# First projection with B and C weights apart, constants ahead of block 1, squares added ahead of TensorE's sum, blocks 36 and 119 in two pieces

## The chip, the cores and the metric

The kernel runs on the eight cores of one Trainium2 chip. Each core runs the same program on its own rows; no core waits for another. The time is that of the slowest core, in microseconds of the device. The engines of a core are TensorE (PE in the profile, its weight loads PEld), VectorE (DVE), ScalarE (ACT), GpSimd (POOL) and SyncE (SP), which issues most of the DMAs.

## The reference, cut to what matters

One inference step of a decoder with two layers: a Mamba-2 mixer (layer 0) and a chunked gMLP mixer (layer 1), each followed by a squared-ReLU MLP. Four cores hold the four chunks of a prompt of 512 rows, four hold two single-token samples each. What the change touches is the mixer of layer 0, the first MLP and the end of the second:

```python
proj = h @ w_in                      # z, x, B, C and dt
xbc = silu(conv(x, B, C))            # 4 taps
y, h_final = ssd_scan(xs, dt, A, Bm, Cm, h0)
y = (y + xs * d_skip) * silu(z)
yg = y in 8 groups of 256
yg = yg * rsqrt(mean(yg * yg) + eps) # per group
x = x + (yg * norm_g) @ w_out
x = x + square(relu(rmsnorm(x) @ w_up)) @ w_down
```

## The kernel before

All products that need full precision are made from split operands: a weight block of 128 x 2048 numbers is copied to a rounded high part (ScalarE, L1049, in `prepare`), the low part is the rest (VectorE, L1326, same function name; L1334 for half a block), and TensorE does three matmuls, high x high, high x low and low x high. There are 120 blocks. SP loads them in order into 11 raw buffers (L500) and waits, before it refills one, until both parts of the block that was in it are made. The high and low parts have three buffers (a fourth later), so ScalarE also waits until TensorE has used the block that stood there (`used`).

Blocks 0 to 31 are the weights of the Mamba mixer: for each of eight groups g one block "bc" (128 columns B, 128 columns C), one "x" and one "z", and pieces "o" of the output projection between. Blocks 32 to 63 are the first MLP, 64 to 87 the gMLP mixer, 88 to 119 the second MLP. In an MLP the up blocks of column c + 1 come ahead of the two down blocks of column c; block 36 is the first half of down 0, block 119 the last block of all.

The start: ScalarE and VectorE normalise the rows, TensorE turns them into eight tiles of features in PSUM (L634), ScalarE copies each to its high part (L1072) and VectorE makes the low part (L1352). `first_unit` then computes the B columns of group 0. Block 0 is loaded in two pieces, by feature tiles (0 to 3, 4 to 7, B and C columns side by side). The low part of the first piece is made by VectorE after feature tile 0, that of the second by GpSimd (L545), and the high part of the second by ScalarE between features. Among these products stand the step products (`step_products`, for dt). ScalarE copies their result (L1076) after it has prepared blocks 1 and 2, and TensorE turns that copy by tokens (L652, `time_steps`).

The loop over groups: in turn g TensorE does B, C, x, x and z of group g (`project`), and between these the scan of group g - 1 in four steps. `scan_4(g - 2)`, after the B unit of turn g, sums the squares of the gated y over the 256 channels with a matmul against ones (L784, two matmuls of 128 x 128 in float32, each recorded as two passes). The squares come from ScalarE (`y_squares`, L1140) at the end of turn g - 1. On VectorE a turn is: conv taps, scan inputs, states, and between these the low parts of blocks (`prepare_next`); two of them close each turn from 1 to 6:

```python
for g in range(GROUPS):
    taps(g, 0)
    ...
    prepare_next()
    if g and g < GROUPS - 1:
        prepare_next()
```

On ScalarE a turn ends with the gate's activation of z (L1182), a block, `silu`, a block, `y_squares(g - 1)`; the next one begins with `tap0` (L1108).

In the MLP `a_low` (L1616) makes the low part of the turned activations, which the down products need; for column 0 it stands behind the low part of block 36. The last products (`accumulate_last`) run over blocks 118 and 119 twice, first for columns 0 to 511, then for 512 to 1023, so that the first half of the output can be added, squared (L1303) and multiplied by the last gain (L1602) while the second is computed.

`HALVED` names the blocks whose low part VectorE makes in two pieces with a wait for each, `POOL_LOWS` those whose low part GpSimd makes.

Of the kernel before, what the change touches and what calls it, by code (L numbers as in the profile page):

```python
# [47 lines left out]
DT_EARLY = 3  # L48
HI_PLACE = 5
# [107 lines left out]
POOL_LOWS = (B_MLP0 + 1, B_CM + 1, B_MLP1 + 1)  # L157

HALVED = (o_block(2, 1), B_MLP0, B_MLP0 + 2)


def program(nc):
# [25 lines left out]
    with ctx:  # L188
# [148 lines left out]
        def aT(src, c):  # L337
# [6 lines left out]
        first_landed, first_done = sem("first_landed"), sem("first_done")  # L344
# [24 lines left out]
            sem("st_mm"), sem("hprev_done"), sem("st_mul"), sem("st_add"), [sem("st_stored0"), sem("st_stored1")])  # L369
        y_mm, y1_done, yz_done, ysq_done, rms_mm = sem("y_mm"), sem("y1_done"), sem("yz_done"), sem("ysq_done"), sem("rms_mm")  # L370
# [99 lines left out]
        def _(sp):  # L470
# [9 lines left out]
            sp.dma_start(raw(1), w_in_blocks[1]).then_inc(w_landed[1], 16)  # L480
            for dst, src in ((mask[:, :], mask_in), (tokmask[:, 0, :], tokmask_in), (sel[:, 0, :], sel_in), (cstate[:, :, :, :], cstate_in),
                             (rows[:, 0, :], rows_in[0].partition_broadcast(P)), (cnext[:, :, :, :], cnext_in)):
                sp.dma_start(dst, src).then_inc(const_landed, 16)  # L483
            for b in range(2, BLOCKS):
                slot, before = raw_slot(b)
                if before is not None:
                    sp.wait_ge(hi_done, highs(before))
                    low_made(sp, before)
                    if before == 0:
                        sp.wait_ge(first_done, 2)  # L490
# [9 lines left out]
                sp.dma_start(raw(b), w_in_blocks[b]).then_inc(w_landed[slot], 16)  # L500
# [8 lines left out]
        def _(pool):  # L509
# [5 lines left out]
            def mask_a(g):  # L515

                for i in range(2):
# [25 lines left out]
              .then_inc(wdt_lo_done, 1)  # L543
            pool.wait_ge(first_done, 1)
            nc.gpsimd.tensor_tensor(low(0)[:, HB // 2:], raw(0)[:, HB // 2:], high(0)[:, HB // 2:].bitcast(F32),  # L545
                                    ALU.subtract).then_inc(first_done, 1)
# [41 lines left out]
            pool.wait_ge(pool_lo_done, 1)  # L588
# [15 lines left out]
        def _(pe):  # L604
# [6 lines left out]
            def weights(b, k):  # L611
                return [w.rearrange("p (k n) -> p k n", k=k) for w in (high(b), low(b))]

# [61 lines left out]
            def first_unit():  # L675

                block_ready(0)
                w_hi0, w_lo0 = weights(0, KT)
                out = ps[:, unit_bank(0, 0), :]
                for k in range(KT):  # L680
                    if k == KT // 2:
                        pe.wait_ge(first_done, 1)
                    pe.wait_ge(h_lo_done, k + 1)
                    pe.matmul(out, w_hi0[:, k, 0:P], h_hi[:, k, :], start=k == 0, stop=False)
                    pe.matmul(out, w_hi0[:, k, 0:P], h_lo[:, k, :], start=False, stop=False)
                    if k < KT // 2:
                        pe.matmul(out, w_lo0[:, k, 0:P], h_hi[:, k, :], start=False, stop=False)

                pe.wait_ge(wdt_lo_done, 1)
                pe.wait_ge(cleared, 1)  # L690
                step_products(0, DT_EARLY)
                pe.wait_ge(first_done, 2)
                for k in range(KT // 2, KT):
                    mm = pe.matmul(out, w_lo0[:, k, 0:P], h_hi[:, k, :], start=False, stop=k == KT - 1)
                mm.then_inc(unit_done, 1)

            def project(g, i):
# [5 lines left out]
                w = weights(b, KT)  # L703
                hs = (h_hi, h_lo)
                for k in range(KT):
# [3 lines left out]
                    elif i == 1:  # L709

                        t0 = MAIN - 4
                        pe.matmul(ps[:, bank, 0:2 * (TS - t0)].rearrange("p (a t) -> p a t", a=2), w[0][:, k, P:2 * P],  # L712
                                  h[:, :, k, t0:TS], start=k == 0, stop=False)
                        mm = pe.matmul(ps[:, bank, 0:TS - t0], w[1][:, k, P:2 * P], h[:, 0, k, t0:TS],  # L714
# [60 lines left out]
            def scan_4(g):  # L775

                pe.wait_ge(ysq_done, g + 1)
# [5 lines left out]
                for i in range(2):  # L783
                    mm = pe.matmul(rms_at(g), ones[:, :], y_sq[:, i, :], start=i == 0, stop=i == 1)  # L784
                mm.then_inc(rms_mm, 1)

            def accumulate(b, left, tile, first=False):

                block_ready(b)
                w = weights(b, 2)  # L790
                for k in range(2):
                    for half in range(2):
# [61 lines left out]
            for g in range(GROUPS):  # L854
                for i in range(5):
# [4 lines left out]
                    if g == 0:  # L860
                        if i == 0:
                            step_products(DT_EARLY, KT).then_inc(dt_mm, 1)
                        elif i == 1:
# [58 lines left out]
            def down_last(b, j, norm):  # L922
                pe.wait_ge(a_lo_done, j + 1)
                accumulate_last(b, (aT(h_hi, j), aT(h_lo, j)), 0, norm)
# [108 lines left out]
        def _(act_e):  # L1033
            split = [0]

            def prepare(end):

                for b in range(split[0], min(end + 1, BLOCKS)):
                    if b == WHOLE:
                        continue  # L1040
                    landed(act_e, b)
                    before = split_buffer(b)[1]
# [31 lines left out]
            prepare(2)  # L1074
# [3 lines left out]
            nc.scalar.activation(rows[:, 0, R_A:R_A + HEADS], rows[:, 0, R_A:R_A + HEADS], ACT.Exp).then_inc(dt_act, 1)  # L1078

# [236 lines left out]
        def _(dve):  # L1316
            split = [0]

            def prepare(end):

                for b in range(split[0], min(end + 1, BLOCKS)):
                    if b in POOL_LOWS or b == WHOLE:
                        continue
                    dve.wait_ge(hi_done, highs(b))
                    cols = slice(0, HB // 2 if b == 0 else HB)
# [29 lines left out]
            prepare(2)  # L1355
# [9 lines left out]
            nc.vector.memset(tapped[:, :, 1], 0.0).then_inc(tap_sum, 1)  # L1365

# [153 lines left out]

            for g in range(GROUPS):
                taps(g, 0)
# [36 lines left out]

            prepare(o_block(3, 1))  # L1560
# [22 lines left out]
            def add_products(n, last):  # L1583

                prepare(last + 1)
                for half in range(2):
# [11 lines left out]
                    else:  # L1598
# [213 lines left out]
```

## Time and profile before

| what | us |
|---|---|
| median of 3 runs (lowest, highest) | 542.22 (540.02, 542.96) |
| the profiled execution's own time | 541.35 |
| its span, the slowest core (core 5) | 539.6 |
| spans of the other cores | 536.9 to 537.8 |
| TensorE, VectorE, ScalarE, GpSimd busy, core 5 | 519.0, 446.9, 395.4, 58.0 |

The page shows the slowest core. Busy time is the time in which an engine had an instruction; its share of the span is an average over stages that have different limits. A timeline row gives start, duration, engine, line, operation, result and operands, and in square brackets how long the engine stood before it and what released it. Several instructions of one kind are merged to one row with their count. The granted clock is the share of 2.4 GHz that TensorE got.

### The profile page before, as it was taken

The numbers are of one execution on the slowest core, as the hardware profiler recorded it, in microseconds if no ns is written. First come the engines' busy times: TensorE is split into PE (matmuls) and PEld (weight loads), VectorE is DVE, ScalarE is ACT, GpSimd is POOL, SyncE is SP. The second block draws the span as 40 slices with busy tenths as digits, with TensorE's granted clock in tenths as the row PEclk, the third lists the DMA queues.
The fourth block names the chain that finished last, engine by engine and source line by source line (L and its number), as shares of the span: only waits on it lengthen the run. The fifth ranks groups of instructions, "written<-read, shape, count | busy, mean of one in ns | idle before, by whom it ended". The sixth has DMA issues, their size and how long they took to land.

```text
span 539.6 us, 7224 instructions; the slowest of 8 cores (536.9 to 539.6 us)
## 1 busy us (share of the span) xinstructions
PE 519.0 (96%) x2700; PEld 432.8 (80%) x2700; DVE 446.9 (83%) x559; ACT 395.4 (73%) x454; POOL 58.0 (11%) x68
## 2 busy tenths in 40 slices
PE   3999999999999999999999999999999999999995
PEld 3778888888888888988668888887788887888873
DVE  2658889898989988889779888878899869888884
ACT  5657658575747586668698887879997689688872
POOL 2301201010101020201125000030000030000000
PEclk9989999999999999999999999999999999999998
DMA  8896434353545364618896999999999999999961
GB/s 207 309 338 220 155 118 157 117 157 118 155 160 193 109 197 183 222 71 278 256 341 233 312 335 344 338 341 341 336 338 338 346 347 336 347 326 343 349 258 39
DMA packets 21507, 134.97 MB, mean 250 GB/s; under 512 B 3072, under 2 KB 3904, under 8 KB 6240
## 3 DMA queue, kind: packets, MB, share of 16 engines
q1 hardware_dynamic: 19584, 129.53, 71.3%
q0 software_dynamic: 1888, 4.98, 2.9%
q8 instruction: 22, 0.36, 0.3%
q14 instruction: 13, 0.11, 0.1%
HBM read 131.65 MB, written 2.79 MB: 249 GB/s over the span
## 4 chain that ended last, share of the span: by engine, by line
PE 78%; ACT 8%; DMA 6%; issue 3%; DVE 2%; SPq 2%; ACTq 0%
PE ps L608 64%; DMA w_raw<-w_blocks 6%; ACT w_hi L1049 3%; PE ps L740 2%; PE ps L712 2%; DVE w_lo L1326 2%; PE ps L749 2%; ACT h L1049 2%; PE ps L915 1%; PE ps L768 1%; PE ps L771 1%; SPq L483 1%; PE ps L784 1%; PE ps L730 1%; PE ps L714 1%
## 5 line engine op out<-in xcount | busy, mean ns | idle before, releaser
L1326 DVE TENSOR_TENSOR w_lo<-w_raw,w_hi 128x2048 fp32r<-128x2048 f32 (+1 forms) x81 | 183.2, 2280 | 33.2 <-ACT w_hi L1049 32.6
L608 PE MATMUL ps<-w_hi,h 128*128 128x512 f32 (+1 forms) x656 | 198.1, 376 | 3.0 <-DVE h L1616 1.5
L1049 ACT ACTIVATE w_hi<-w_raw 128x2048 fp32r<-128x2048 f32 (+1 forms) x83 | 156.4, 1897 | 9.5 <-DMA w_raw<-w_blocks 5.7
L608 PEld LDWEIGHTS ps<-w_hi,h 128*128 128x128 f32 x656 | 119.6, 188 | 26.2 <-DVE h L1616 2.4
L608 PE MATMUL ps<-w_lo,h 128*128 128x512 f32 (+1 forms) x328 | 121.1, 369 | 0.0
L608 PE MATMUL ps<-h,w_hi 128*128 128x512 f32 x368 | 116.1, 397 | 0.0
L608 PEld LDWEIGHTS ps<-h,w_hi 128*128 128x128 f32 x368 | 68.8, 190 | 13.7
L608 PE MATMUL ps<-h,w_lo 128*128 128x512 f32 x184 | 72.4, 393 | 0.0
L608 PEld LDWEIGHTS ps<-w_lo,h 128*128 128x128 f32 x328 | 61.9, 189 | 9.4
L608 PE MATMUL ps<-h 128*128 128x512 f32 x264 | 64.6, 392 | 0.1
L608 PEld LDWEIGHTS ps<-h 128*128 128x128 f32 x264 | 49.3, 188 | 11.2 <-issue 0.5
L1414 DVE SCALAR_TENSOR_TENSOR arena<-ps,feat_sb,arena 128x511 f32<-128x511 f32 (+2 forms) x72 | 53.7, 746 | 1.7
L1326 DVE TENSOR_TENSOR h<-w_raw,h 128x2048 fp32r<-128x2048 f32 x18 | 41.1, 2286 | 2.2 <-ACT h L1049 2.2
L608 PEld LDWEIGHTS ps<-h,w_lo 128*128 128x128 f32 x184 | 34.9, 190 | 7.5
L1049 ACT ACTIVATE h<-w_raw 128x2048 fp32r<-128x2048 f32 x20 | 38.2, 1908 | 0.6 <-PE ps L608 0.4
L1108 ACT ACTIVATE arena<-ps,feat_sb 128x512 f32<-128x512 f32 x24 | 18.6, 777 | 22.3 <-PE ps L608 22.3
L1229 ACT ACTIVATE h<-ps 128x512 fp32r<-128x512 f32 x20 | 12.0, 599 | 26.0 <-PE ps L915 26.0
L1326 DVE TENSOR_TENSOR w_lo<-arena,w_hi 128x2048 fp32r<-128x2048 f32 x11 | 25.0, 2288 | 5.1 <-ACT w_hi L1049 5.1
L1049 ACT ACTIVATE w_hi<-arena 128x2048 fp32r<-128x2048 f32 x13 | 24.7, 1909 | 1.9 <-PE ps L608 1.9
L1182 ACT ACTIVATE arena<-ps 128x256 f32<-128x256 f32 x8 | 3.1, 384 | 26.6 <-PE ps L608 26.6
L556 POOL DMA_DIRECT2D arena<-hstate x8 | 4.6, 576 | 131.7 <-DVE arena L1470 131.7
L1616 DVE TENSOR_TENSOR h<-ps,h 128x512 fp32r<-128x512 f32 x20 | 13.7, 687 | 4.0 <-ACT h L1229 4.0
(223 smaller groups left out, 679.3 us busy)
## 6 DMA issues: line engine op xcount, KB each, us to landing
w_raw<-w_blocks SPq DMA_DIRECT2D x102, 1024.0 KB, 15.8
arena<-w_blocks SPq DMA_DIRECT2D x17, 1024.0 KB, 14.2
arena<-hstate POOLq DMA_DIRECT2D x8, 256.0 KB, 3.0
st_out<-arena POOLq DMA_DIRECT2D x8, 256.0 KB, 3.0
arena<-x_in SPq DMA_DIRECT2D x3, 512.0 KB, 5.5
w_raw<-w_blocks SPq DMA_DIRECT2D x2, 512.0 KB, 11.5
x<-x_in SPq DMA_DIRECT2D x1, 512.0 KB, 8.4
arena<-wmix POOLq DMA_DIRECT2D x1, 512.0 KB, 10.7
```

The costliest lines, as they stand in the source:

```text
L483: sp.dma_start(dst, src).then_inc(const_landed, 16)
L608: mm = pe.matmul(out, left[a], right[b], start=first and n == 0, stop=last and n == 2)
L712: pe.matmul(ps[:, bank, 0:2 * (TS - t0)].rearrange("p (a t) -> p a t", a=2), w[0][:, k, P:2 * P], h[:, :, k, t0:TS], start=k == 0, stop=False)
L714: mm = pe.matmul(ps[:, bank, 0:TS - t0], w[1][:, k, P:2 * P], h[:, 0, k, t0:TS], start=False, stop=k == KT - 1)
L740: mm = pe.transpose(ps[:, bank, c * CH:(c + 1) * CH], a[:, n, c * CH:(c + 1) * CH], ident[:, :])
L749: pe.matmul(ps[:, B_BTR, GD:2 * GD], b_tok[:, c, :], xdt[:, c, :], start=c == 0, stop=c == NC - 2)
L1049: nc.scalar.activation(high(b)[:, cols], raw(b)[:, cols], ACT.Copy).then_inc(hi_done, 1)
L1108: nc.scalar.activation(act_tile(g, i), src, ACT.Identity, bias=feat[:, c0 + 4:c0 + 5], scale=feat[:, c0 + 3:c0 + 4]).then_inc(tap0_done, 1)
L1229: nc.scalar.activation(aT(h_hi, j), ps[:, turned(j), :].rearrange("p (k t) -> p k t", t=CH), ACT.Copy)\
L1326: nc.vector.tensor_tensor(low(b)[:, cols], raw(b)[:, cols], high(b)[:, cols].bitcast(F32), ALU.subtract).then_inc(lo_done, 1)
L1414: nc.vector.scalar_tensor_tensor(out=dst, in0=src, scalar=feat[:, c0 + tap:c0 + tap + 1], in1=dst, op0=ALU.mult, op1=ALU.add).then_inc(tap ...
L1616: nc.vector.tensor_tensor(aT(h_lo, j), ps[:, turned(j), :].rearrange("p (k t) -> p k t", t=CH), aT(h_hi, j).bitcast(F32), ALU.subtract).th ...
```

## The change

1. Block 0 and the other "bc" blocks hold B for all eight feature tiles in their first half and C in the second. `first_unit` needs only the first half of block 0: it starts on the high part, does the step products between, and the products with the low part last. Both low halves of block 0 are made by GpSimd, the high part of the second half by ScalarE after the eight features. The six loads of constants are issued ahead of block 1 instead of behind it, and block 2 is prepared after the step products' copy (ScalarE) and after the work on the conv state (VectorE).
2. For groups 0 to 6 VectorE adds the two halves of the squares, and TensorE sums the one result with one matmul instead of two. The addition for group g - 2 is the first thing in turn g, that for group 6 follows the loop. Group 7 stays as it was.
3. Block 36 joins `HALVED`, and `a_low` of column 0 stands between its halves.
4. Block 119 is loaded and split in two pieces. The last products run over 118 and 119 once, feature tile by feature tile, both halves of the columns in each; the multiplications by the last gain follow both additions.

The diff, cut:

```diff
-POOL_LOWS = (B_MLP0 + 1, B_CM + 1, B_MLP1 + 1)
-HALVED = (o_block(2, 1), B_MLP0, B_MLP0 + 2)
+POOL_LOWS = (0, B_MLP0 + 1, B_CM + 1, B_MLP1 + 1)
+HALVED = (o_block(2, 1), B_MLP0, B_MLP0 + 2, B_MLP0 + 4)
...
-            sp.dma_start(raw(1), w_in_blocks[1]).then_inc(w_landed[1], 16)
             for dst, src in ((mask[:, :], mask_in), (tokmask[:, 0, :], tokmask_in), (sel[:, 0, :], sel_in), (cstate[:, :, :, :], cstate_in),
                              (rows[:, 0, :], rows_in[0].partition_broadcast(P)), (cnext[:, :, :, :], cnext_in)):
                 sp.dma_start(dst, src).then_inc(const_landed, 16)
+            sp.dma_start(raw(1), w_in_blocks[1]).then_inc(w_landed[1], 16)
...
+            pool.wait_ge(hi_done, 1)
+            nc.gpsimd.tensor_tensor(low(0)[:, 0:HB // 2], raw(0)[:, 0:HB // 2], high(0)[:, 0:HB // 2].bitcast(F32),
+                                    ALU.subtract).then_inc(first_low, 1)
             pool.wait_ge(first_done, 1)
...
             def first_unit():
-                block_ready(0)
-                w_hi0, w_lo0 = weights(0, KT)
+                pe.wait_ge(hi_done, 1)
+                w_hi0, w_lo0 = halves_of(0, 0)
                 out = ps[:, unit_bank(0, 0), :]
                 for k in range(KT):
-                    if k == KT // 2:
-                        pe.wait_ge(first_done, 1)
                     pe.wait_ge(h_lo_done, k + 1)
...
+                    pe.matmul(out, w_hi0[:, k, :], h_hi[:, k, :], start=k == 0, stop=False)
+                    pe.matmul(out, w_hi0[:, k, :], h_lo[:, k, :], start=False, stop=False)
+                    if k == B_DECAY:
+                        pe.wait_ge(wdt_lo_done, 1)
+                        pe.wait_ge(cleared, 1)
+                    if k >= B_DECAY:
+                        mm = step_products(0 if k == B_DECAY else k, k + 1)
+                mm.then_inc(dt_mm, 1)
+                pe.wait_ge(first_low, 1)
+                for k in range(KT):
+                    mm = pe.matmul(out, w_lo0[:, k, :], h_hi[:, k, :], start=False, stop=k == KT - 1)
                 mm.then_inc(unit_done, 1)
...
             def scan_4(g):
-                pe.wait_ge(ysq_done, g + 1)
+                if g < GROUPS - 1:
+                    pe.wait_ge(y_summed, g + 1)
+                else:
+                    pe.wait_ge(ysq_done, g + 1)
...
-                for i in range(2):
-                    mm = pe.matmul(rms_at(g), ones[:, :], y_sq[:, i, :], start=i == 0, stop=i == 1)
+                last = 0 if g < GROUPS - 1 else 1
+                for i in range(last + 1):
+                    mm = pe.matmul(rms_at(g), ones[:, :], y_sq[:, i, :], start=i == 0, stop=i == last)
                 mm.then_inc(rms_mm, 1)
...
+            def accumulate_end(b, left):
+                for j in range(2):
+                    w = weights(b + j, 2)
+                    for k in range(2):
+                        if j == 0 and k == 0 or j == 1 and k == 1:
+                            block_ready(b + j)
+                        elif j:
+                            pe.wait_ge(last_low, 1)
+                        for half in range(2):
+                            mm = three(ps[:, ACC + half, :], [t[:, 2 * j + k, :] for t in left],
+                                       [p[:, k, half * 512:(half + 1) * 512] for p in w], False, j == 1 and k == 1)
+                            if j == 1 and k == 1 and half == 0:
+                                mm.then_inc(acc_half, 1)
+                    mm.then_inc(w_used, 1)
...
-                if k == HI_PLACE:
-                    act_e.wait_ge(first_landed, 16)
-                    nc.scalar.activation(high(0)[:, HB // 2:], raw(0)[:, HB // 2:], ACT.Copy).then_inc(first_done, 1)
...
-            prepare(2)
+            act_e.wait_ge(first_landed, 16)
+            nc.scalar.activation(high(0)[:, HB // 2:], raw(0)[:, HB // 2:], ACT.Copy).then_inc(first_done, 1)
+            prepare(1)
             act_e.wait_ge(dt_mm, 1)
             nc.scalar.activation(dt_rows[:, 0, :], ps[0:2 * HEADS, B_DECAY, :], ACT.Copy).then_inc(dt_copied, 1)
...
+            prepare(2)
...
+            def sum_squares(g):
+                dve.wait_ge(ysq_done, g + 1)
+                nc.vector.tensor_tensor(y_sq[:, 0, :], y_sq[:, 0, :], y_sq[:, 1, :], ALU.add).then_inc(y_summed, 1)
+
             for g in range(GROUPS):
+                if g > 1:
+                    sum_squares(g - 2)
                 taps(g, 0)
...
+            prepare(o_block(2, 0))
+            sum_squares(GROUPS - 2)
             prepare(o_block(3, 1))
...
                 for c in range(FC):
-                    if c:
+                    if c == 1 and n == 0:
+                        prepare(base + 3)
+                        prepare_half(base + 4, 0)
+                        a_low(0)
+                        prepare_half(base + 4, 1)
+                    elif c:
```

Left out: the two loads and the two splits of block 119, the slices that go with the new layout of the "bc" blocks, and the order of the last gains. `prepare(o_block(2, 0))` after the loop finds its blocks done in the last turn.

## Rows read from the trace of the kernel before

**Rows 1.** The page: span, busy time by engine, GB/s in 40 slices

```profile
span 539.6 us, 7224 instructions; the slowest of 8 cores (536.9 to 539.6 us)
...
PE 519.0 (96%) x2700; PEld 432.8 (80%) x2700; DVE 446.9 (83%) x559; ACT 395.4 (73%) x454; POOL 58.0 (11%) x68
...
GB/s 207 309 338 220 155 118 157 117 157 118 155 160 193 109 197 183 222 71 278 256 341 233 312 335 344 338 341 341 336 338 338 346 347 336 347 326 343 349 258 39
```

**Rows 2.** Spans and granted clocks of the cores

```profile
core 5: 539.6 us, clock 0.994
...
core 7: 537.8 us, clock 0.996
```

**Rows 3.** Timeline of core 5, first projection

```profile
15.52 2.42 ACT L1072 ACTIVATE h<-ps,feat_sb 128x512 fp32r<-128x512 f32 x4
15.65 1.61 DVE L1326 TENSOR_TENSOR w_lo<-w_raw,w_hi 128x1024 fp32r<-128x1024 f32 x1
...
17.19 4.69 DVE L1352 SCALAR_TENSOR_TENSOR h<-ps,feat_sb,h 128x512 fp32r<-128x512 f32 x7
...
17.32 0.50 PE L684 MATMUL ps<-h,w_hi 128*128 128x512 f32 x1 [1.11 <-DVE w_lo L1326]
...
27.07 0.28 PE L712 MATMUL ps<-h,w_hi 128*128 128x264 f32 x1
...
27.59 1.92 ACT L1049 ACTIVATE w_hi<-w_raw 128x2048 fp32r<-128x2048 f32 x1 [5.17 <-DMA w_raw<-w_blocks]
...
30.03 1.08 PE L652 MATMUL ps<-arena 64*128 64x32 f32 x8 [0.99 <-ACT arena L1076]
```

**Rows 4.** Windows: busy time, then granted clock, DMA share, GB/s

```profile
core 5: us, PE busy (x) PEld busy (x) DVE busy (x) ACT busy (x) POOL busy (x), PEclk, DMA share, GB/s
31.00:36.00 5.00, 5.00 (x16) 3.94 (x16) 4.38 (x13) 1.76 (x5) 0.00 (x0) 0.66 1.01 341
281.00:284.00 3.00, 1.72 (x8) 1.13 (x7) 3.00 (x4) 3.00 (x2) 0.00 (x0) 1.00 0.96 350
```

**Rows 5.** Timeline of core 5, ends of loop turns

```profile
75.68 0.38 ACT L1182 ACTIVATE arena<-ps 128x256 f32<-128x256 f32 x1 [3.41 <-PE ps L608]
...
77.90 4.61 DVE L1326 TENSOR_TENSOR w_lo<-w_raw,w_hi 128x2048 fp32r<-128x2048 f32 x2 [1.18 <-ACT w_hi L1049]
...
80.09 0.40 ACT L1140 ACTIVATE arena<-arena 128x256 f32<-128x256 f32 x1
...
80.95 0.61 PE L784 MATMUL ps<-arena,ones 128*128 128x128 f32 x4
...
81.32 0.48 PE L730 MATMUL ps<-yT_hi,ones 128*128 128x512 f32 x1
...
221.83 4.61 DVE L1326 TENSOR_TENSOR w_lo<-w_raw,w_hi 128x2048 fp32r<-128x2048 f32 x2 [1.17 <-ACT w_hi L1049]
...
224.89 0.61 PE L784 MATMUL ps<-arena,ones 128*128 128x128 f32 x4
...
247.75 4.49 DVE L1326 TENSOR_TENSOR w_lo<-w_raw,w_hi 128x2048 fp32r<-128x2048 f32 x2
...
249.33 0.61 PE L784 MATMUL ps<-arena,ones 128*128 128x128 f32 x4
```

**Rows 6.** Timeline of core 5, ahead of block 36's products

```profile
283.00 2.28 DVE L1326 TENSOR_TENSOR w_lo<-w_raw,w_hi 128x2048 fp32r<-128x2048 f32 x1
...
283.02 0.50 PE L608 MATMUL ps<-w_hi,h 128*128 128x512 f32 x1 [1.28 <-DVE h L1616]
```

**Rows 7.** Timeline of core 5, the last products

```profile
529.22 0.50 PE L608 MATMUL ps<-w_hi,h 128*128 128x512 f32 x1 [0.70 <-DVE w_lo L1326]
...
531.62 0.63 ACT L1303 ACTIVATE arena<-x 128x512 f32<-128x512 f32 x1 [4.70 <-DVE x L1595]
```

**Rows 8.** Timeline of core 5, two other additions on VectorE

```profile
53.49 0.26 DVE L1551 TENSOR_TENSOR arena<-arena 128x96 f32<-128x96 f32 x1
...
61.47 0.42 DVE L1442 TENSOR_TENSOR arena<-arena 128x256 f32<-128x256 f32 x1
```

More of the change, by code:

```diff
@@ L612, in weights, with halves_of @@
                 return [w.rearrange("p (k n) -> p k n", k=k) for w in (high(b), low(b))]
+            def halves_of(b, part):
+                cols = slice(part * HB // 2, (part + 1) * HB // 2)
+                return [w[:, cols].rearrange("p (k n) -> p k n", k=KT) for w in (high(b), low(b))]
             def block_ready(b):
@@ L1040, in prepare @@
                         continue
+                    before = split_buffer(b)[1]
+                    if b == BLOCKS - 1:
+                        act_e.wait_ge(last_landed, 16)
+                        used(act_e, before)
+                        nc.scalar.activation(high(b)[:, 0:HB // 2], raw(b)[:, 0:HB // 2], ACT.Copy).then_inc(last_high, 1)
+                        landed(act_e, b)
+                        nc.scalar.activation(high(b)[:, HB // 2:], raw(b)[:, HB // 2:], ACT.Copy).then_inc(hi_done, 1)
+                        continue
                     landed(act_e, b)
-                    before = split_buffer(b)[1]
                     if before is not None:
@@ L1323, in prepare @@
                         continue
+                    if b == BLOCKS - 1:
+                        dve.wait_ge(last_high, 1)
+                        nc.vector.tensor_tensor(low(b)[:, 0:HB // 2], raw(b)[:, 0:HB // 2], high(b)[:, 0:HB // 2].bitcast(F32),
+                                                ALU.subtract).then_inc(last_low, 1)
+                        dve.wait_ge(hi_done, highs(b))
+                        nc.vector.tensor_tensor(low(b)[:, HB // 2:], raw(b)[:, HB // 2:], high(b)[:, HB // 2:].bitcast(F32),
+                                                ALU.subtract).then_inc(lo_done, 1)
+                        continue
                     dve.wait_ge(hi_done, highs(b))
-                    cols = slice(0, HB // 2 if b == 0 else HB)
+                    cols = slice(0, HB)
                     nc.vector.tensor_tensor(low(b)[:, cols], raw(b)[:, cols], high(b)[:, cols].bitcast(F32),
@@ L1597, in add_products @@
                         low_features(n, half)
-                    else:
-                        cols = slice(half * 512, (half + 1) * 512)
-                        dve.wait_ge(x_added, 2 * n + half + 1)
-                        dve.wait_ge(gfin_landed, 16)
-                        nc.vector.tensor_tensor(y_tile[:, 0, cols], x[:, cols], gfin[:, 0, cols], ALU.mult).then_inc(gained, 1)
+                for half in range(2 if n == 3 else 0):
+                    cols = slice(half * 512, (half + 1) * 512)
+                    dve.wait_ge(x_added, 2 * n + half + 1)
+                    dve.wait_ge(gfin_landed, 16)
+                    nc.vector.tensor_tensor(y_tile[:, 0, cols], x[:, cols], gfin[:, 0, cols], ALU.mult).then_inc(gained, 1)
             def norm(n, third):
@@ L1721 @@
         if kind == "bc":
-            blocks.append(tiles(np.concatenate([w_in[:, b0:b0 + N], w_in[:, b0 + GROUPS * N:b0 + GROUPS * N + N]], axis=1)))
+            blocks.append(np.concatenate([tiles(w_in[:, b0:b0 + N]), tiles(w_in[:, b0 + GROUPS * N:b0 + GROUPS * N + N])], axis=1))
         elif kind == "x":
```

49 lines of the change are left out of this document (23 added, 26 removed).

## The prediction, made before the changed kernel was run

> **What bounds the kernel now.** Start with the page: the matmul row fills 96% of a span of 539.6 us [rows 1]. So TensorE is the path nearly everywhere, and an edit is priced by one question: does TensorE do less, does it wait less, or does it wait where it did not? The cores come next [rows 2]. Core 5, the profiled one, is the slowest at 539.6 us, core 7 is next at 537.8. What sets core 5 apart is seen in the timeline of the first projection [rows 3]: ScalarE waited 5.17 us for block 2 until 27.59, the copy of the step products stood behind that, TensorE stood for 0.99 us until 30.03 and did eight tiny matmuls there. Its granted clock then averaged 0.66 from 31 to 36 us [rows 4]: half of full speed, 1.2 for 2.4 GHz, for part of the time, 5 x 0.34 = 1.7 us lost. 0.99 + 1.7 = 2.7 us of core 5 is that one event, so a core without it stands at about 537, and core 7's 537.8 is the one to beat. The execution took 541.35 us, so 1.75 lies around its span; the median of the three runs shown, 542.22, is 0.87 above it. I make the sum on core 7's 537.8 with durations from core 5, which runs the same program.
>
> Then the places where an edit touches a queue: the end of each group of the scan, where the new addition stands on VectorE [rows 5], the start of block 36 [rows 6] and the end of the kernel [rows 7].
>
> **First projection.** Today TensorE waits 1.11 us until 17.32 for the low parts of half of block 0 [rows 3]. That subtraction (1.61 us on VectorE from 15.65) also delays seven of the eight low parts of the features, which run 17.19 to 21.88. From there TensorE has 22 matmuls of 512 columns to do before the C part begins at 27.07: 5.19 us, 0.236 each. After the change GpSimd makes these low parts too (in time: they are read only after the last step product), so VectorE goes on as soon as ScalarE has copied feature tile 1, near 16.2 (second start of the four copies from 15.52, 0.60 each), and the fourth low part is ready at 16.2 + 3 x 0.67 = 18.2. TensorE then has 34 matmuls with nothing to wait for: 18.2 + 34 x 0.236 = 26.2. Gain 0.85 us, on every core; bounds 0 and 1.11, the whole wait. The step products also end some 2 us earlier than the C part begins, so their copy no longer stands behind block 2: core 5's event goes, which takes its 2.7 us and makes it a core like the others.
>
> The constants move ahead of block 1 on SP's queue, so block 1 lands later. No byte is added ahead of block 2, so block 1 lands by 27.59 at the latest; at the 338 GB/s of the slice from 27 us [rows 1] its megabyte takes 3.1 us, so 24.5 is my estimate. ScalarE's copy (1.92 us, the row at 27.59) and VectorE's subtraction (2.28, [rows 6]) bring it to 28.7. TensorE wants it after the C part (26.2 + 1.97 = 28.2; today it runs from 27.07 to 30.03 - 0.99) and eight small matmuls of 1.08 us, at 29.3. Free, by half a microsecond. At the late bound it costs 27.6 + 4.2 - 29.3 = 2.5 us (a rival below). GpSimd's second subtraction ends later than today's, so the refill of block 0's buffer and the first state load start later; both are wanted tens of microseconds on. Price 0.
>
> **Squares added ahead of the sum.** This removes half of four matmul passes per group: 80.95 to 81.32 is 0.37 us, so 0.19 for each of seven groups [rows 5]. What it adds is a wait, and the place matters. The addition for group g stands at the top of loop turn g + 2 on VectorE, behind the two block subtractions that close turn g + 1. TensorE asks for it after the next B unit. In the first such group the squares are there at 80.49 (80.09 + 0.40), TensorE begins its sum at 80.95, but VectorE is in its two subtractions until 77.90 + 4.61 = 82.51. In the last one that has this pattern it is 221.83 + 4.61 = 226.44 against 224.89: 1.55 us late, as in the first (1.56). So the pattern holds for six groups, 0 to 5 (the first and the last of them are in [rows 5]).
>
> Could VectorE be earlier once TensorE is later? No: its first subtraction waits for ScalarE's copy of that block, which follows the gate's activation at 75.68, which waits for TensorE's z unit. Both sides hang on the same z unit, so the lag repeats in each turn. The addition itself, 128 x 128, lies between a 128 x 96 (0.26) and a 128 x 256 (0.42) [rows 8]; nearest the first, 0.28. It ends at 82.8, TensorE starts at about 82.8 in place of 80.95, 1.85 later, less 0.19: 1.65 us per group, bounds 1.55 and 1.8. Six make 9.9 us. Queued behind TensorE's wait are the decay sums and the transposes of the next scan, then everything.
>
> Group 6 stands after the loop, behind one subtraction of a pair: 247.75 + 2.25 + 0.28 = 250.3 against 249.33: 0.95 late, less 0.19, 0.8 us. Group 7 keeps its two matmuls. The seven additions cost VectorE 2 us beside TensorE's waits, nothing more. Sum of this part: +10.7, bounds 9.9 and 11.6.
>
> **Block 36 in two pieces.** TensorE waits 1.28 us until 283.02 for the low part of the turned activations, which VectorE makes after all of block 36 [rows 6]. With half of block 36 behind it, that comes 1.14 us earlier. But VectorE's next subtraction, block 37 from 283.00 to 285.28, is not moved, and TensorE, twelve matmuls later, would have wanted it at 283.02 + 12 x 0.236 = 285.85. So at most 0.5 us stays; and from there to the end the queues move 312 to 349 GB/s from 297 us on [rows 1], so blocks can't come earlier on all cores. I take 0.3; bounds 0 and 0.5.
>
> **Block 119 and the end.** TensorE waits 0.70 us until 529.22 for block 119's low parts [rows 7]. With all of block 118 done first and 119 in halves there is work until the first half is ready, so this goes. In exchange the first half of the columns is closed 3 matmuls before the end, 0.7 us, where today it is 12: the first square on ScalarE at 531.62 moves next to the second, and I charge 0.25 us for the part of it that no longer hides. Gain 0.45; bounds 0.7 and -0.2.
>
> **Sum.** -0.85 + 10.7 - 0.3 - 0.45 = +9.1 on a core without the event: 537.8 + 9.1 = 546.9, with 1.75 around it 548.6 us, 1.2% above the median.
>
> **The clock.** TensorE's wait of 1.28 us at 281.7 left the granted clock at 1.00 [rows 4], with dense matmuls on both sides; the drop in core 5 came after 0.99 us of standing followed by tiny matmuls. The new waits, 1.8 us, stand between dense stretches but are longer than any that the trace shows in the loop. I take no drop. The Trainium skill, "TensorE: Matmul & The Clock Gate", section "HAM oscillation", speaks against the change here: a kernel whose engine waits in every tile can fall to half rate in every tile. By that rule each of the six waits would cost another 1.7 us, and the sum would be 558.8 us; no row here shows a wait of this length.
>
> **Rivals.**
> 1. Faster. The wait does not arise, because VectorE has the second subtraction behind it when TensorE asks: it decides at 1.8 us of lag in each group. Then the sums give 7 x 0.19 = 1.3 us and the whole is 537.8 - 0.85 - 1.3 - 0.3 - 0.45 = 534.9, with 1.75 around it 536.7 us. For it speaks only that VectorE stands still for 1.18 us ahead of the pair [rows 5], a time that would do if ScalarE's copy came earlier; against it, that the copy hangs on the z unit. Chance 0.06.
> 2. The clock drops after some of the new waits: 1.7 us each. One on the slowest core gives 550.3, two 552.0, all six 558.8. For it: the waits are longer than those that passed. Against it: the dense work around them. Chance 0.13.
> 3. The constants hold up block 1 to 27.59: TensorE loses 2.5 us ahead of the x unit, as core 5 does now, perhaps with the clock: 551.1 to 552.8. Against it: the constants are small. Chance 0.06.
> 4. The waits are partly made up elsewhere, half of them staying: 543.3 us. Chance 0.03.
>
> **How the numbers follow.** The forecast, 548.6 us, has 0.72; its own bounds, all terms at one end, make 547.1 and 551.4. To hold 8 in 10 the range takes in rival 3 and one or two drops of rival 2 above, and half a microsecond below for the spread of single runs (three lie within 2.9 us): 546.5 to 552.5. About 0.5% is what a measurement of this kernel can tell from no change, so 539.5 to 544.9 counts as the same: 0.03 for rival 4 and, out of the forecast's 0.72, 0.01 for mixtures with it; faster 0.06; slower 0.90.
>
> **What would show it.** In the changed kernel TensorE's waits should list the group sum (the matmul of ones and squares) behind VectorE's addition, six times some 1.8 us and once 0.95; turns of the loop should be 1.65 us longer; VectorE's pair of subtractions should still start about 2.2 us after the gate's activation. The C part should begin near 26.2 on core 5, no wait for the copied step products should stand, and no core should be 2 us above the rest for a drop at 31 us. The wait ahead of block 36's products should shrink and a smaller one ahead of block 37's appear; the wait of 0.70 at the end should be gone. I am wrong if the sum finds its squares added in time, or if the clock row shows half speed in the loop.

## The result and the profile after

| | before | changed |
|---|---|---|
| median, us | 541.97 (540.02 to 542.96) | 552.98 (550.89 to 553.61) |
| profiled execution, us | 541.35 | 553.61 |
| its slowest span, us | 539.6 (core 5) | 551.8 (core 6) |
| its fastest span, us | 536.9 (cores 4, 6) | 545.8 (core 4) |

The ratio is 1.0195, interval 1.0177 to 1.0213: slower, as forecast, but 0.5 us above the range that ended at 552.5. Medians and ratios here and below are of the executions in which both dies ran near full clock; the others, 564 to 609 us long, are left out. The table already says where to look. The fastest cores lost 8.9 us, the slowest 12.2; the ends of the kernel before lay 2.7 us apart (536.9 and 539.6), and now 6.0 lie between them:

```profile
core 0: 546.0 us, clock 0.998
core 1: 549.4 us, clock 0.997
...
core 4: 545.8 us, clock 0.998
...
core 6: 551.8 us, clock 0.995
core 7: 545.9 us, clock 0.999
```

**What all cores share.** TensorE's waits in the changed kernel, core 0, begin with the sum of squares behind VectorE's addition (us in total, times, longest). All eight cores have this same row:

```profile
engine line waited for: us in total, times, longest us
PE ps L796 <- DVE arena L1571: 10.8, 7, 1.7
PE ps L644 <- DVE arena L1392: 7.5, 2, 6.9
PE ps L613 <- DVE w_lo L1373: 1.0, 2, 0.5
PE ps L613 <- DVE h L1672: 0.4, 2, 0.2
```

The timeline of core 0 at the first of them answers to the end of turn in [rows 5]. VectorE is in its two subtractions until 74.47 + 4.62 = 79.09, though the squares are there at 77.07; its addition comes behind, and TensorE stands for 1.67 us:

```profile
74.47 4.62 DVE L1373 TENSOR_TENSOR w_lo<-w_raw,w_hi 128x2048 fp32r<-128x2048 f32 x2 [1.17 <-ACT w_hi L1088]
...
76.66 0.41 ACT L1179 ACTIVATE arena<-arena 128x256 f32<-128x256 f32 x1
...
77.29 0.39 PE L613 MATMUL ps<-h,w_lo 128*128 128x512 f32 x1
...
79.01 0.28 DVE L1571 TENSOR_TENSOR arena<-arena 128x128 f32<-128x128 f32 x1
...
79.35 0.49 PE L796 MATMUL ps<-arena,ones 128*128 128x128 f32 x2 [1.67 <-DVE arena L1571]
...
79.59 0.48 PE L738 MATMUL ps<-yT_hi,ones 128*128 128x512 f32 x1
```

From the last product of the B unit to the first of the next scan is 79.59 - 77.29 = 2.30 us. The same place on core 0 of the kernel before:

```profile
78.16 0.40 PE L608 MATMUL ps<-h,w_lo 128*128 128x512 f32 x1
78.39 0.61 PE L784 MATMUL ps<-arena,ones 128*128 128x128 f32 x4
78.75 0.48 PE L730 MATMUL ps<-yT_hi,ones 128*128 128x512 f32 x1
```

That is 0.59, so 1.71 more; the six groups have 2.29 or 2.30 for 0.59 or 0.60, group 6 has 1.43 for 0.60. 6 x 1.70 + 0.83 = 11.0 us on core 0.

**What the slowest core has besides.** Core 6 has one wait more, 2.3 us near the end (cores 1, 2, 3 and 5 have it at 0.3 to 1.5 us, cores 0, 4 and 7 not at all). In its timeline ScalarE waits for block 118 until 531.82; the activation of the last column and its square stand behind that copy, and TensorE's transposes behind the square:

```profile
531.82 1.92 ACT L1088 ACTIVATE h<-w_raw 128x2048 fp32r<-128x2048 f32 x1 [1.53 <-DMA w_raw<-w_blocks]
...
533.64 0.67 ACT L1287 ACTIVATE arena<-ps,rstd 128x512 f32<-128x512 f32 x1
...
534.34 0.63 ACT L1292 ACTIVATE arena<-arena 128x512 f32<-128x512 f32 x1
535.02 0.66 PE L944 MATMUL ps<-ident,arena 128*128 128x128 f32 x4 [2.29 <-ACT arena L1292]
```

Then the granted clock falls. The windows of core 6 (busy time of five engines, granted clock, DMA share, GB/s) show TensorE standing for most of the stretch ahead of the fall, then half of full speed, 1.2 for 2.4 GHz:

```profile
533.00:536.00 3.00, 0.98 (x7) 0.90 (x8) 2.23 (x1) 2.22 (x4) 0.00 (x0) 1.00 0.09 38
536.00:539.40 3.40, 3.40 (x10) 2.66 (x9) 2.86 (x4) 2.29 (x4) 0.00 (x0) 0.50 0.02 5
```

Against core 0, core 6 is 1.1 us late by the last sum of squares (its first projection began later), loses 3.1 between there and the last transposes (2.29 of it in the wait shown) and 1.6 at half clock: 5.8 us. Core 1, at 549.4, is late in another way: its C part begins at 29.30 where core 0's begins at 26.23, and its input rows landed later too (ScalarE takes up the last of them at 12.84 us, on core 0 at 10.72); behind the last sum of squares it loses only 0.25 us to core 0 on the way to the last transposes. The half clock does not follow from the wait alone: in a second profile of the changed kernel (below) core 6 stands for 2.42 us at the same place and keeps a granted clock of 1.00 from 536.0 to 539.4, while core 4 stands for 1.87 and falls to 0.52 (534.4 to 537.8). Why one falls and the other does not stays open.

### The profile page after: what moved, and what is told of

The parts are those of the page before. It is cut to its first block, busy times and chain, and to the rows that moved or that the text cites. A ratio compares the mean times of both kernels' runs of the same rounds, so it can differ in the third digit from the quotient of the medians.

```text
span 551.8 us, 7206 instructions; the slowest of 8 cores (545.8 to 551.8 us)
## 1 busy us (share of the span) xinstructions
PE 520.7 (94%) x2686; PEld 431.3 (78%) x2686; DVE 447.2 (81%) x567; ACT 396.4 (72%) x455; POOL 60.5 (11%) x69
## 4 chain that ended last, share of the span: by engine, by line
PE 71%; ACT 12%; DVE 8%; DMA 5%; issue 3%; SPq 0%; ACTq 0%
PE ps L613 56%; ACT w_hi L1088 7%; DVE w_lo L1373 5%; DMA w_raw<-w_blocks 4%; PE ps L720 2%; PE ps L748 2%; DMA x<-x_in 2%; PE ps L757 2%; ACT h L1088 1%; PE ps L944 1%; PE ps L776 1%; PE ps L779 1%; PE ps L796 1%; PE ps L722 1%; PE ps L738 1%
## 5 line engine op out<-in xcount | busy, mean ns | idle before, releaser
L1373 DVE TENSOR_TENSOR w_lo<-w_raw,w_hi 128x2048 fp32r<-128x2048 f32 x79 | 179.4, 2288 | 32.0 <-ACT w_hi L1088 31.7
L1088 ACT ACTIVATE w_hi<-w_raw 128x2048 fp32r<-128x2048 f32 (+1 forms) x82 | 154.5, 1896 | 9.9 <-DMA w_raw<-w_blocks 6.2
L1373 DVE TENSOR_TENSOR w_lo<-arena,w_hi 128x2048 fp32r<-128x2048 f32 x10 | 22.7, 2286 | 2.7 <-ACT w_hi L1088 2.7
L1221 ACT ACTIVATE arena<-ps 128x256 f32<-128x256 f32 x8 | 3.1, 384 | 24.9 <-PE ps L613 24.9
L520 POOL TENSOR_TENSOR yT_hi<-mask_sb,arena 128x512 fp32r<-128x512 f32 x8 | 9.4, 1173 | 74.2 <-PE ps L749 58.0
```

What stands on the lines that cost most here:

```text
L520: nc.gpsimd.tensor_tensor(a_masked[i], mask[:, :].unsqueeze(1).broadcast_to([P, HPG, CH]), a_parts[:, i, HPG * g:HPG * g + HPG].unsqueeze( ...
L1088: nc.scalar.activation(high(b)[:, cols], raw(b)[:, cols], ACT.Copy).then_inc(hi_done, 1)
L1373: nc.vector.tensor_tensor(low(b)[:, cols], raw(b)[:, cols], high(b)[:, cols].bitcast(F32), ALU.subtract).then_inc(lo_done, 1)
```

## The experiments

The experiments were measured in three sets, some quarter of an hour apart and the third on another chip. The kernel before had a median of 545.51, 541.62 and 540.74 us in them; so each ratio is to the kernel before of its own set.

**The squares undone.**

```diff
-                if g > 1:
-                    sum_squares(g - 2)
...
-                last = 0 if g < GROUPS - 1 else 1
-                for i in range(last + 1):
+                for i in range(2):
```

> The changed kernel with the squares summed as before (two matmuls, no addition on VectorE); the other three parts stay. The trace of the changed kernel has six waits of 1.66 us and one of 0.79 at the sum of squares on every core, 10.75 us, and saves about 1.2 us of matmuls; so every core should lose 9.5 us: undisturbed cores 545.9 - 9.5 = 536.4 us. Theory: the slowest core's extra 5 to 6 us (core 6: a wait of 2.28 us at 532.7 us behind a late block 118, then half clock) has nothing to do with the squares, so the slowest core stays 3 to 6 us above the fastest, and the time is 541.5 to 544. Rival: the waits in the scan also bring about the late blocks at the end; then the slowest core is within 2 us of the fastest and the time is 538 to 540.

545.39 us, 0.9982 (0.9961 to 1.0003) of the kernel before: over the 541.5 to 544 expected, in a set whose kernel before is 3.5 us longer as well. The waits at the sums are gone, but the slowest core stands 4.0 to 8.7 us above the fastest, where the theory had 3 to 6 and the rival at most 2. In the profile:

```profile
core 5: 543.8 us, clock 0.998
core 6: 535.2 us, clock 0.997
```

The fastest core is 1.4 us under the fastest that the kernel before had in this set (536.6). The slowest core is at 541 to 544 us by the run, that of the kernel before at 542 to 545. In the profile seven of the eight cores wait 1.1 to 2.4 us for the last square: late weights come without the added squares as well, and the rival falls. How much of the other three parts' gain reaches the slowest core is not shown, as the interval of the ratio holds all of the 1.4 us (0.9974) and none of it.

**The squares alone, on the kernel before.** The edit is the change's own lines for the squares.

> The kernel before with the squares' addition alone. Theory: the waits come from this part alone, 6 x 1.66 + 0.79 less 1.2 saved, so every core is 9.5 us longer: undisturbed cores 536.9 + 9.5 = 546.4 us, the time 541.97 + 9.5 = 551.5. If the end of the changed kernel (block 119 in pieces, the new order of the last products) or its start makes the blocks late, the slowest core here stands no more above the rest than in the kernel before (about 3 us); if the squares do it, 5 us or more and the time is 553.

555.92 us, 1.0195 (1.0147 to 1.0242), 10.4 us over its set's kernel before and over the 551.5 to 553 expected; each core has the row "10.8, 7, 1.7". With the run above: the loss is all in this part. The expectation's test by the slowest core decides nothing: it stands 4.8 to 8.1 us above the fastest, but so it does in the kernel before of this set (4.4 to 8.7). Its old start also kept the event at 30 us, on core 7: a wait of 1.2 us for the copied step products, then

```profile
32.20:35.60 3.40, 3.40 (x9) 2.66 (x9) 3.26 (x11) 0.81 (x2) 0.00 (x0) 0.50 0.96 330
```

**The addition on GpSimd.**

```diff
-                    sum_squares(g - 2)
...
+                    pool.wait_ge(ysq_done, g)
+                    nc.gpsimd.tensor_tensor(y_sq[:, 0, :], y_sq[:, 0, :], y_sq[:, 1, :], ALU.add).then_inc(y_summed, 1)
```

> The changed kernel with the addition of the squares on GpSimd, at the end of its turn of the loop, where nothing is queued ahead of it but a stored state. Theory: the wait came only from the two block subtractions ahead of the addition on VectorE; GpSimd (0.73 us for 128x256 in this trace, so about 0.4 for 128x128) has the sum at about 80.49 + 0.4 = 80.9, when TensorE asks (80.95): the seven waits go, at most 0.2 us each is left, and the undisturbed cores are at 545.9 - 10.75 = 535.2, 536.5 at most; time 541 to 543. Rival: TensorE has another reason to wait there (the squares of ScalarE themselves late); then the waits stay near 1.66 us and the time at 553.

555.44 us, 1.018 (1.0133 to 1.0228): the expectation missed, though the rival's reason is not it either. Core 6, second of the sums:

```profile
104.48 4.61 DVE L1375 TENSOR_TENSOR w_lo<-w_raw,w_hi 128x2048 fp32r<-128x2048 f32 x2 [1.17 <-ACT w_hi L1090]
...
107.15 2.25 POOL L570 TENSOR_TENSOR arena<-arena 128x128 f32<-128x128 f32 x1 [3.00 <-ACT arena L1181]
...
109.45 0.49 PE L798 MATMUL ps<-arena,ones 128*128 128x128 f32 x2 [1.77 <-POOL arena L570]
```

GpSimd begins as soon as the squares are there (107.07) and ends at 109.40, 0.31 us after VectorE's second subtraction (109.09). That repeats in the six groups; the seventh, beside another place of the subtraction, takes 1.65. GpSimd was free and yet did not finish ahead of VectorE: the queue was taken away, the wait stayed.

**The last square ahead of block 118's copy.**

```diff
-                    prepare(b + (AHEAD if c else 2))
+                    if n == 0 or c < FC - 1:
+                        prepare(b + (AHEAD if c else 2))
+                    else:
+                        prepare(b + 2)
```

> The changed kernel with one order changed on ScalarE: in the last column of the second MLP the activation and its square come ahead of the copy of block 118, not behind it. Theory: on the slow cores the wait of TensorE at 532 us (0.3 to 2.3 us) is for that square, which stands behind a copy that waits for block 118's transfer; with the square first that wait goes and at most 0.9 us comes back at block 118 itself, so the slowest core falls by 1.5 to 3.5 us and the time is 549.5 to 551.5; undisturbed cores stay at 545.9. Rival: the late block itself is the limit, and TensorE waits for its low part just as long: 553, with the wait under block 118's products.

553.98 us, 1.0159 (1.0116 to 1.0202), over the 549.5 to 551.5 expected and near the rival's 553. No core waits for the last square any more, but core 7 now waits 1.0 us for block 118's low part and up to 1.6 for the low part of the turned activations, which VectorE makes behind it. On that core the rival is right: the block itself is late. What the order alone is worth stays open: the changed kernel itself is not in this set, and its ratios of the two others (1.0195, 1.0167) lie inside this interval.

**The addition between the two subtractions.**

```diff
-                if g > 1:
-                    sum_squares(g - 2)
...
+                if g == GROUPS - 1:
+                    sum_squares(g - 1)
                 prepare_next()
                 if g and g < GROUPS - 1:
+                    sum_squares(g - 1)
                     prepare_next()
```

> The changed kernel with VectorE's addition of the squares moved from the top of the next turn to between the two block subtractions that close the turn (in the last turn ahead of its one). Theory: the 10.75 us are nothing but the place in VectorE's queue. The first subtraction ends at 80.2, the squares are there at 80.49, so the sum is ready at 80.8 and TensorE asks at 80.95: all seven waits go, and every core loses 10.75 us: undisturbed cores 545.9 - 10.75 = 535.2; the second subtraction is 0.6 us later in each turn, which VectorE's 0.7 us of idle time in the next turn covers. Rival: that delay isn't covered and comes back as waits of up to 0.6 us a turn, 3.6 us in all: 538.8 on undisturbed cores.

540.90 us, 0.9981 (0.9961 to 1.0001); the fastest core of each run is at 533.8 to 534.4, about 1 us under the 535.2 expected, and the rival's 538.8 is out. VectorE waits 0.33 us for the squares between its subtractions, and TensorE finds the sum ready (core 0):

```profile
75.10 2.29 DVE L1373 TENSOR_TENSOR w_lo<-w_raw,w_hi 128x2048 fp32r<-128x2048 f32 x1 [1.17 <-ACT w_hi L1088]
...
77.72 0.29 DVE L1571 TENSOR_TENSOR arena<-arena 128x128 f32<-128x128 f32 x1 [0.33 <-ACT arena L1179]
77.92 0.39 PE L613 MATMUL ps<-h,w_lo 128*128 128x512 f32 x1
77.93 2.28 DVE L1373 TENSOR_TENSOR w_lo<-w_raw,w_hi 128x2048 fp32r<-128x2048 f32 x1
78.14 0.41 PE L796 MATMUL ps<-arena,ones 128*128 128x128 f32 x2
78.31 0.48 PE L738 MATMUL ps<-yT_hi,ones 128*128 128x512 f32 x1
```

78.31 - 77.92 = 0.39 us, 0.20 less than in the kernel before. The later second subtraction costs nothing in the turns (29.27 us from one sum to the next in the long ones, the sum aside, in both), and 0.5 us once, behind the last. The same operation in another place of the same queue, on a core that nothing else holds up: 11 us lost, or 1 gained.

**The changed kernel again.**

> The changed kernel once more, beside the kernel before on one chip, for the other runs of this set to stand against. On undisturbed cores 545.9 us, as in its first profile. Theory: the slowest core is set by how fast the weights arrive in the last 250 us, so its excess over the fastest core is 3 to 6 us here as in the kernel before, and the ratio of the times is 1.017 to 1.021. Rival: the changed end makes it worse than in the kernel before: ratio 1.022 or more.

550.94 us, 1.0167 (1.0124 to 1.0209); the fastest core at 545.6, the slowest at 550.8 in the profile and 548.2 to 549.8 in the other three runs. The slowest core's excess is 2.2 to 5.2 us and varies by the run, a little under what the theory expected; the rival, a changed end that makes it worse, falls. This set alone would have been inside the range.

**Fewer weights.** Both kernels with 3 of 120 MB not loaded:

```diff
-                sp.dma_start(raw(b), w_in_blocks[b]).then_inc(w_landed[slot], 16)
+                loaded = HB // 4 if b in (60, 61, 62, 63) else HB
+                sp.dma_start(raw(b)[:, 0:loaded], w_in_blocks[b, :, 0:loaded]).then_inc(w_landed[slot], 16)
```

> The changed kernel with three quarters of the loads of blocks 60 to 63 left out (3 MB of 120; the products of those blocks use what stood in the buffers, so the output isn't the reference's). 3 MB at 340 GB/s are 9 us of lead for every later block. Theory: the slowest core's 5 us over the others are late weights alone. With 9 us of lead no block from 64 to 119 is late, all cores end within 2 us of the fastest at 545.9, and the time is 547.5 to 549.5, where the forecast had it. Rival: the excess has another cause (the clock, or the order of the last products); then it stays, and the time is 552 or more.

> The kernel before with the same three quarters of the loads of blocks 60 to 63 left out. Theory: the same late weights set its slowest core in most runs; with 9 us more of lead all cores end within 1 us of 537, but for one that has the event at 30 us (2.7 us): 538.5 to 541, and against the changed kernel with the same loads left out the difference is 9 us, the sum of the forecast for an undisturbed core. Rival: the kernel before isn't held up by its weights: no change, 542 to 546 by the chip.

549.03 us (548.92 to 549.07) for the changed kernel and 539.65 (539.13 to 542.93) for the one before: 9.4 us between them. The cores of the changed kernel fall together, no arithmetic left out but 3 MB of loads:

```profile
core 0: 546.5 us, clock 0.996
...
core 3: 547.3 us, clock 0.998
...
core 6: 546.3 us, clock 0.998
```

This is the run that settles it. The slowest core is 4.5 us under that of the changed kernel's first profile, and four runs agree within 0.15 us where the full kernel's spread over 2.7. From the last sum of squares to the last transposes all eight cores take 261.4 to 261.5 us, where the full kernel's took 261.4 to 264.6, and none waits for the last square. The 1.0 us that is left between the cores is there by the last sum of squares (269.5 to 270.5): it comes from the start, which the loads left out do not touch. Both expectations hold, 9 us and 9.4.

**The good place, fewer weights.**

> The changed kernel with the addition between the two subtractions, and with three quarters of the loads of blocks 60 to 63 left out as in the two runs before (the products of those blocks use what stood in the buffers). With no late weights the sums of the parts should show whole: the changed kernel so loaded took 549.03 us; TensorE's time at the seven sums falls by 11.0 (six times 2.30 to 0.60, once 1.43 to 0.60) and by 0.2 us for each of the seven halved sums: 549.03 - 11.0 - 1.4 = 536.6, which is 3.0 us under the kernel before so loaded (539.65). Rival: without its waits the scan asks for weights earlier and the late blocks come back: 538 or more, with the wait for the square of the last column in the trace.

537.84 us, 1.2 more than expected and 1.8 under the kernel before so loaded, which was measured in the second set; by the ratios to their own sets, 0.9944 and 0.9962, it is 1.0 under. The rival's late blocks are not in the trace: no core waits for the last square. The slowest core, 7, has something of its own at 43 us, behind the small matmuls of the decay sums; core 0 (second row) does not:

```profile
43.50:46.90 3.40, 3.40 (x18) 3.40 (x17) 2.73 (x5) 1.85 (x3) 0.00 (x0) 0.50 0.58 229
...
43.50:46.90 3.40, 3.40 (x25) 3.19 (x24) 3.37 (x5) 1.96 (x4) 0.00 (x0) 1.00 0.79 270
```

At half clock it lost 1.7 us (3.4 us at 0.50), and with 1.7 less the core would be at 534.3, with the rest. The run without such a core (all at 534.8 to 535.3) took 536.99.

**The old end, fewer weights.** The edit takes back the change's lines for block 119.

> The changed kernel with block 119 loaded and split whole and the last products in their old order, the other three parts as changed, and three quarters of the loads of blocks 60 to 63 left out as before (the products of those blocks use what stood in the buffers). Traces of undisturbed cores: from the last turn of activations to the last product 9.48 us before and 8.45 after, from there to the end 6.5 before and 6.7 after. So the end gains 0.8 us (0.45 in the forecast), and this kernel takes 549.03 + 0.8 = 549.8; by the forecast 549.5. Rival: the gain of TensorE is given back by the squares and gains behind it: 549.0.

550.51 us, 1.5 over the 549.03 of the other set and so over the 549.8 expected. The slowest spans, 547.8 to 548.0 for 547.2 to 547.3, show 0.6 of that; the other 0.9 lies outside the spans (2.6 us around them here, 1.7 there) and is not explained.

**The best version, and its neighbour without the new order on ScalarE.**

> The changed kernel with the addition between the two subtractions, and with ScalarE's activation and square of the last column ahead of the copy of block 118: a kernel meant to be faster than the one before. Theory: undisturbed cores at 534, 3 us under the kernel before; the slowest core is set by the weights, of which no byte less is loaded, and gains 0.5 to 2 us from the square that no longer stands behind block 118: 0.993 to 0.997 of the kernel before. Rival: late weights hold up TensorE at block 118 itself just as long: 0.998 as without the new order.

> The changed kernel with the addition between the two subtractions, once more, beside the one that also has the new order on ScalarE. Undisturbed cores at 534, the slowest core 3 to 6 us above: 0.997 to 0.999 of the kernel before. If it is as fast as its neighbour, the order on ScalarE brings nothing.

537.98 us, 0.9957 (0.9941 to 0.9974), as expected, and 539.11 us, 0.9961 (0.9943 to 0.9978), just under the 0.997 to 0.999 expected. Both are 0.4% faster than the kernel before; their intervals overlap, so what the new order adds is not shown. Core 1 of the second, at 540.8, still has the wait for the last square, and no core of the first has it:

```profile
PE ps L944 <- ACT arena L1292: 2.4, 1, 2.4
```

## Why the prediction missed

**The sign and the waits: right.** Seven waits at the group sum, 1.67 and 0.79 us, on all cores; 1.70 a group for a forecast of 1.65, 0.83 for 0.8, 11.0 for 10.7 us in the whole. The saving of 0.19 a group is real (0.20 where the sum is on time).

**The start: right on three cores, not on every core.** On core 0 the C part began at 27.12 and begins at 26.23, 0.89 us earlier for a forecast of 0.85:

```profile
24.41 1.98 PE L702 MATMUL ps<-h,w_lo 128*128 128x512 f32 x8
24.61 0.59 ACT L1114 ACTIVATE arena<-ps 64x512 f32<-64x512 f32 x1 [2.16 <-PE ps L653]
...
26.23 0.28 PE L720 MATMUL ps<-h,w_hi 128*128 128x264 f32 x1
```

But the forecast put the gain "on every core" and named 26.2 for core 5, where the C part began at 27.07 [rows 3] and now begins later:

```profile
27.62 0.28 PE L720 MATMUL ps<-h,w_hi 128*128 128x264 f32 x1
```

Cores 0, 4 and 7 begin at 25.98 to 26.23, the other five at 27.12 to 29.30; the mean is 27.17 for 27.35 before, and 26.74 for 27.34 in the two kernels with fewer loads, so the gain is 0.2 to 0.6 us on the mean. Core 5's last input rows are taken up at 12.39 us here and were at 11.04 before, core 0's at 10.72 and 10.78. The wait for the low parts that the forecast removed is 0.6 to 1.3 us on seven cores of the kernel before and absent on core 1. That later rows make a later C part fits these figures; no run shows it alone.

ScalarE's copy of the step products (second row) no longer stands behind a block, and no core shows the event at 30 us. ScalarE began its copy of block 1 between 20.5 and 24.9 us, and TensorE never waited for that block, so that rival is out.

**Block 36: right.** On core 0 the wait of 1.27 us became 0.19, and one of 0.49 stands ahead of block 37's products, as expected. From the transposes to the next ones is 0.3 us less, the forecast's figure. Neither this part nor the start was undone by itself in a run; both figures are from the traces.

**The end: the term was too small.** The wait of 0.70 is gone. From the last transposes to the last product core 0 needed 9.48 us before,

```profile
520.85 0.66 PE L915 MATMUL ps<-ident,arena 128*128 128x128 f32 x4
...
530.33 0.39 PE L608 MATMUL ps<-w_hi,h 128*128 128x512 f32 x1
```

and needs 8.45 in the changed kernel, 1.03 less where the forecast had 0.70:

```profile
530.84 0.66 PE L944 MATMUL ps<-ident,arena 128*128 128x128 f32 x4
...
539.29 0.39 PE L613 MATMUL ps<-w_hi,h 128*128 128x512 f32 x1
```

The give-back behind the last product is 6.7 us in both kernels on core 0, and 0.26 more on the mean of all cores, close to the 0.25 that was charged.

**The clock: no drop at the new waits.** From 70 to 262 us core 0 has all seven waits, and the granted clock is 1.00:

```profile
70.00:262.00 192.00, 181.23 (x1081) 155.32 (x1080) 164.90 (x292) 123.80 (x172) 20.62 (x27) 1.00 0.42 153
```

So the second rival is out in the loop; the half clock that did come stands at 536 us, behind the late block. The Trainium skill, "TensorE: Matmul & The Clock Gate", section "HAM oscillation", describes a kernel whose clock falls in every tile because its wait there is longer than its work. The forecast's 558.8 us left that condition out: here waits of 1.67 us stand in turns of some 29 us, and none of them brought a drop. Rivals 1 and 4 are out as well: no sum found its squares in time, and no wait was made up later.

**The step that failed** is the one ahead of the sum: "a core without it stands at about 537, and core 7's 537.8 is the one to beat". The sum of the parts was right for a core that nothing else holds up: 537.0 on core 0 became 546.0, 9.0 us for a forecast of 9.1, and 9.4 with fewer weights loaded. Some of that closeness is luck: on core 0 the waits cost 0.3 us more than forecast and the end gained 0.5 more. But the time is that of the slowest of eight cores, and taking core 5's event away does not make the slowest core like the others. A second thing sets it, the weights that land late in the second MLP, and the forecast gave it no term. Core 6 ends 4.9 us above the 546.9 of the sum, and 3.1 of late weights with 1.6 of half clock behind them make 4.7. Core 3's row for the wait was in the trace of before, 0.8 us at 521; the rows at 312 to 349 GB/s were read, but only to cut the gain of block 36. The range below 548.6 had half a microsecond for the spread of runs and nothing above but rivals 2 and 3, neither of which came; what came, 2.3 us of wait and 1.6 of half clock behind it, was no rival at all. Whether gains ahead of such a wait shorten the slowest core is not shown: with the squares undone, three parts worth 1.4 us on a fast core gave 0.9982, with an interval that holds all of it and none.

## What to carry to other kernels

An operation that is added to an engine's queue costs what stands ahead of it, not what it takes: 0.28 us of addition cost 11 us at the top of a turn and gained 1 between two subtractions. Sum a change on a core that nothing else disturbs, but forecast the slowest: read the waits of every core, and give each event that hits some of them a term of its own. Where transfers are the spread, a run with a few per cent of the loads left out shows the compute path clean.

## What was not expected of the hardware

GpSimd does not get past VectorE's subtraction: an addition of 128x128 took 2.25 us and ended 0.31 us after the subtraction beside it, in six groups of six, though a subtraction twice as large took GpSimd 0.72 us early in the changed kernel (cores 1 and 6, 16 us). The Trainium skill, "SBUF — State Buffer", section "Who interferes with whom", states that a VectorE instruction with both inputs in SBUF contends with a GpSimd instruction that reads SBUF; the trace agrees. So an idle GpSimd was not a free one here.

Eight cores that all load weights do not get them at one pace, and each run differs: the same kernel before took 540.7 to 545.5 us by the set, while its fastest core stayed at 535.9 to 538.5 in every run. Which core gets its weights late, and why a set of runs has more of it than another, stays open.
